# A hybrid decoder layer on eight cores: LayerNorm's last tile behind the first output residuals, two conv taps in the input stage, a closing norm in two wide multiplies, and the sums of phase ends put first

### Which function is being tuned?

```python
x = x + 0.5 * swiglu(rmsnorm(x, g1), w1g, w1u, w1d)
h = rmsnorm(x, gm)
z = h @ w_in + b_in
u = z[..., :C] * sigmoid(z[..., C:2*C])              # C = 512
c = depthwise_causal_conv(u_ext, w_dw, b_dw)         # 31 taps along the positions
c = silu(layernorm(c, ln_g, ln_b))
q = multiscale_pool(p_ext, pos0, w_pool, pool_scale) # windows 2, 4, 8, 16
x = x + concatenate([c, q]) @ w_out + b_out
x = x + 0.5 * swiglu(rmsnorm(x, g2), w2g, w2u, w2d)
y = rmsnorm(x, norm_final)
def swiglu(x, wg, wu, wd): return (silu(x @ wg) * (x @ wu)) @ wd   # 1024 -> 2816 -> 1024
```

### What does the change do?

- `KH` becomes (8, 10): for G = 1 the taps 8 and 9 of channel blocks 0 and 1 are gathered in `head` too and are given out in the input stage (`conv(14)` in place of `conv(10)` behind the last `z`). `out_phase(0)` gives out one tap at the chunks n = 1 and 5 only, no longer at n = 9 and 13.
- LayerNorm's last tile in `out_phase(1)`: VectorE does residual 0, product and scaling, residual 1, shift, residual 2 and so on. ScalarE does its Silu behind the second square. `copy_chunk` follows the residual by `CLAG` = 4 chunks; ScalarE makes the copy of chunk 0 behind the Silu.
- `down_phase`: the last two chunks of every down phase are reached with a lag of 1, so that the add of the last but one square stands ahead of the last normalises of that phase.
- Closing norm: ScalarE multiplies each chunk (d2, 1, 2, d) by the gain in place, behind its square. VectorE multiplies four chunks at once by the root, in two instructions of 128x1472, and two stores of four chunks each follow, one on ScalarE's queue and one on SP. For this the slots of (d2, 1, 1) and (d2, 1, 2) are laid out anew: chunk (d2, 1, 1, 7) stands in a buffer of the gate results and is loaded once the last gate and up unit is done.

```diff
...
 HMAX = 1104
...
 PEK = ((0, 0, 0, 0), (0, 0, 4, 4))
-KH = 8
+KH = (8, 10)
 LAG = 2
+CLAG = 4
 WARM = 72
...
 LN_AT = ({11: 0, 14: 1}, {9: 0, 11: 1, 13: 2})
...
             slot[ch] = NX + NXE + 2 + ch[3] - 6
...
         if ch[:2] == ("d2", 1):
-            room = list(range(NX, NX + NXE)) + [(count + i) % NX for i in range(NX)]
-            slot[ch] = room[(ch[2] * KC + ch[3]) % len(room)]
+            room = (range(NX, NX + NXE), (*range(KC, NX), NX + NXE + 1), range(KC))
+            slot[ch] = room[ch[2]][ch[3]]
             continue
...
             slot[ch] = count % NX
...
             return ch[0] != "n1"
...
         d_x = [sig(f"d_x{i}", [ch for ch in CHUNKS if SLOT[ch] == i and not pair_end(ch)], 16) for i in range(NX + NXE + 4)]
-        d_st = [sig(f"d_st{i}", [ch for ch in CHUNKS if SLOT[ch] == i and stored(ch)], 16) for i in range(NX + NXE + 4)]
+        d_st = [sig(f"d_st{i}", [ch for ch in CHUNKS if SLOT[ch] == i and stored(ch) and ch[:3] != ("d2", 1, 2)], 16) for i in range(NX + NXE + 4)]
         d_old = sig("d_old", range(2), 16)
...
                 if (kind, G) == ("out", 1):
...
                     xn_order = [ch for ch in xn_order if ch[:2] != ("out", 1)]
-                    for n, ch in enumerate(chunks("out", 1)):
-                        xn_order += [ch] if ch not in BY_ACT else []
+                    seq = chunks("out", 1)
+                    for n in range(len(seq) + CLAG):
+                        xn_order += [seq[n - CLAG]] if n >= CLAG and seq[n - CLAG] not in BY_ACT else []
                         xn_order += [late.pop(0)] if 1 <= n < 7 else []
...
                 xn_order += [("d2", 0, 0, d) for d in range(2)]
+        a_gf = sig("a_gf", range(KC))
+        v_y = sig("v_y", range(2))
+        d_y = [sig(f"d_y{i}", range(1), 16) for i in range(2)]
         v_const = sig("v_const", range(4))
...
         v_un = sig("v_un", [u for u in UNITS if u[0] != "z" or u[2] < 4])
...
             c += COL0[ch[1]] - NMETA
...
             e.dma_start(out=y[ch[3], :, c + skip:c + n], in_=xs(ch)[:, skip:n]).then_inc(d_st[SLOT[ch]].s, 16)
+        def quad(i):
+            return xc_all[:, i * 4 * 512:(i + 1) * 4 * 512].rearrange("p (d n) -> p d n", n=512)[:, :, 0:TILES[1][2][1]]
+        def store_quad(e, i):
+            c, n = TILES[1][2]
+            c += COL0[1] - NMETA
+            e.wait_ge(v_y.s, v_y.at(i))
+            e.dma_start(out=y[4 * i:4 * i + 4, :, c:c + n].rearrange("d p n -> p d n"), in_=quad(i)).then_inc(d_y[i].s, 16)
...
             return (v_gs.s, v_gs.at(u)) if is_deferred(u) else (a_g.s, a_g.at(u))
...
                 elif ANO[ch] >= NSQ:
...
                 e.activation(out=square_of(ch), in_=xs(ch), func=AF.Square).then_inc(a_sq.s, 1)
+                if ch in a_xn.value and ch not in (("out", 1, 0, 0), ("out", 1, 0, 1)):
+                    c0, N = cols(ch)
+                    e.activation(out=xT[1][:, ch[3], c0:c0 + N], in_=xs(ch), func=AF.Identity, scale=cc(C_G2 + ch[3])).then_inc(a_xn.s, 1)
+                if ch[:3] == ("d2", 1, 2):
+                    e.wait_ge(a_sq.s, a_sq.at(ch))
+                    e.activation(out=xs(ch), in_=xs(ch), func=AF.Identity, scale=cc(C_GF + ch[3])).then_inc(a_gf.s, 1)
+                if ch[0] in ("d1", "out"):
+                    store(e, ch)
+            def copy_late(ch):
                 if ch in a_xn.value:
...
                     e.activation(out=xT[1][:, ch[3], c0:c0 + N], in_=xs(ch), func=AF.Identity, scale=cc(C_G2 + ch[3])).then_inc(a_xn.s, 1)
-                if ch[0] in ("d1", "out"):
-                    store(e, ch)
...
                         ln_second(n)
...
             def out_phase(G):
-                if G == 1:
-                    ln_out(1, 2)
-                for ch in chunks("out", G):
+                for n, ch in enumerate(chunks("out", G)):
                     _, _, t, d = ch
                     square(ch)
+                    if (G, n) == (1, 1):
+                        ln_out(1, 2)
+                        for i in (0, 1):
+                            copy_late(("out", 1, 0, i))
                     if G == 1 and t == 0 and d >= 2:
...
                     if (G, t, d) == (1, 1, 1):
...
                     store_y(e, ("d2", 0, 1, i - 4))
...
             root(("d2", 1, 2))
-            for d in range(1, KC, 2):
-                store_y(e, ("d2", 1, 2, d))
+            store_quad(e, 0)
...
         def _(e):
...
                 for _ in range(min(count, len(pending["conv"]))):
...
                     Np = NP[G]
-                    early = c < 2 and k < KH
+                    early = c < 2 and k < KH[G]
                     acc = head[c][:, 0:Np] if early else c32[G][:, c, 0:Np]
-                    was = head[c][:, 0:Np] if c < 2 and k <= KH else acc
-                    if (c < 2 and k == KH) or (c >= 2 and k == 0):
+                    was = head[c][:, 0:Np] if c < 2 and k <= KH[G] else acc
+                    if (c < 2 and k == KH[G]) or (c >= 2 and k == 0):
                         e.wait_ge(pe_u.s, pe_u.at(z_units(G)[-1]))
...
                         e.wait_ge(v_un.s, v_un.at(("z", G, c, len(TILES[G]) - 1)))
...
                 elif n == 14:
...
                     ln_var(1, 2)
-                elif n == 15:
-                    ln_prod(1, 2)
-                    ln_scale(1, 2)
...
                 kind = f"d{f + 1}"
...
                 for n, ch in enumerate(seq):
...
                     residual(ch, ("d", f, G, t, d))
-                    lag = 1 if (kind, G) == ("d2", 1) and n >= len(seq) - 3 else LAG
+                    lag = 1 if n >= len(seq) - 2 else LAG
                     while added < n + 1 - lag:
...
                         added += 1
...
                 seq = chunks("out", G)
-                if G == 1:
-                    ln_shift(1, 2)
                 for n, ch in enumerate(seq):
...
                         add_square(seq[n - LAG])
-                    if ch in v_xn.value and G == 1:
-                        copy_chunk(ch)
+                    if G == 1 and n == 0:
+                        ln_prod(1, 2)
+                        ln_scale(1, 2)
+                    if G == 1 and n == 1:
+                        ln_shift(1, 2)
+                    if G == 1 and n >= CLAG and seq[n - CLAG] in v_xn.value:
+                        copy_chunk(seq[n - CLAG])
                     if G == 1 and 1 <= n < 7:
                         normalise(("d2", 0, 0, n + 1))
-                    if G == 0 and n in ((1, 5, 9, 13) if KH == 8 else (1, 5)):
+                    if G == 0 and n in (1, 5):
                         conv(1)
...
                         for i in (0,) if d == 4 else (2 * d - 9, 2 * d - 8):
...
                     add_square(ch)
...
                     normalise(("out", 0, 0, KC - 1))
+                else:
+                    for ch in seq[-CLAG:]:
+                        if ch in v_xn.value:
+                            copy_chunk(ch)
...
             e.memset(ones_ln[:, :], 1.0 / CC).then_inc(v_const.s, 1)
...
                     z(0, c, t)
...
                         conv(2)
-            conv(2 * KH - 8)
+            conv(2 * KH[0] - 8)
             conv(2)
             e.wait_ge(d_invc.s, d_invc.total())
-            e.wait_ge(v_cv.s, v_cv.at((0, 1, KH)))
+            e.wait_ge(v_cv.s, v_cv.at((0, 1, KH[0])))
             for i, (j, t) in enumerate(gu_order(0, 1)[3:]):
...
                 if i in (2, 5, 8, 11):
...
                         conv(1)
...
                 sample_new(m)
-            conv(2 * KH - 6)
+            conv(2 * KH[1] - 6)
             e.wait_ge(pe_u.s, pe_u.at(z_units(1)[-1]))
...
             out_phase(0)
-            e.wait_ge(v_cv.s, v_cv.at((1, 1, KH)))
+            e.wait_ge(v_cv.s, v_cv.at((1, 1, KH[1])))
             for i, (j, t) in enumerate(gu_order(1, 0)):
...
                     for d in range(4 * i - 4, 4 * i):
...
                 if 3 <= i < 3 + KC:
...
             down_phase(1, 1)
-            for d in range(KC):
-                normalise(("d2", 1, 2, d))
+            e.wait_ge(a_rs.s, a_rs.at(("d2", 1, 2)))
+            for i in range(2):
+                e.wait_ge(a_gf.s, a_gf.at(4 * i + 3))
+                e.tensor_tensor(out=quad(i), in0=quad(i), in1=rr[:, 0:TILES[1][2][1]].unsqueeze(1).broadcast_to([128, 4, TILES[1][2][1]]), op=ALU.mult).then_inc(v_y.s, 1)
...
         def _(e):
...
                 elif SLOT[ch] == NX:
...
                     e.wait_ge(v_cv.s, v_cv.at(conv_order[-1]))
-                if NX + NXE <= SLOT[ch] < NX + NXE + 2:
+                if ch[0] == "d2" and SLOT[ch] == NX + NXE + 1:
+                    e.wait_ge(v_un.s, v_un.at(gu_units(1, 1, ALLJ)[-1]))
+                elif NX + NXE <= SLOT[ch] < NX + NXE + 2:
                     e.wait_ge(v_un.s, v_un.at(("z", 1, 3, 2)))
...
                 if (kind, G) == ("n1", 0):
...
             e.wait_ge(v_dd.s, v_dd.at((1, 3)))
...
```

(5 more changed lines are left out.)

### What does the profiler show before the change?

One profiled execution on the slowest core, in us unless ns is written; L12 is line 12 of the kernel. 1 busy time (PEld: TensorE's weight loads), 2 busy tenths in 40 slices (PEclk: granted clock), 3 DMA queues, 4 the chain that ended last, 5 costly groups with the idle time before them and its releaser, 6 DMA issues.

```text
span 1174.0 us, 19354 instructions; the slowest of 8 cores (1170.5 to 1174.0 us)
## 1 busy us (share of the span) xinstructions
PE 1137.5 (97%) x6289; PEld 614.8 (52%) x6289; DVE 775.4 (66%) x1120; ACT 363.0 (31%) x629; POOL 82.9 (7%) x159
## 2 busy tenths in 40 slices
PE   6999999999999999999999999999989999999996
PEld 3444444444566666666653444444445666666663
DVE  3445555655999999655676989998366544443345
ACT  3323431143213111153644123111476422211121
POOL 1100000010000000001000000000000100000000
PEclk8999999999999999999998999999999999999998
DMA  8999764597444444139896944445328998444022
GB/s 202 172 192 181 156 140 135 108 200 151 74 71 73 72 73 72 60 100 180 139 250 162 214 82 75 78 74 90 54 89 259 189 212 184 73 72 73 1 72 103
DMA packets 63695, 145.42 MB, mean 124 GB/s; under 512 B 7760, under 2 KB 31312, under 8 KB 63568
## 3 DMA queue, kind: packets, MB, share of 16 engines
q0 software_dynamic: 22448, 80.91, 41.6%
q1 hardware_dynamic: 24304, 37.85, 12.0%
q10 hardware_dynamic: 16848, 25.44, 6.0%
HBM read 198.64 MB, written 27.65 MB: 193 GB/s over the span
## 4 chain that ended last, share of the span: by engine, by line
PE 90%; DVE 3%; DMA 3%; ACT 2%; issue 2%; SPq 0%; ACTq 0%; DVEq 0%
PE psu L567 29%; PE psg L562 28%; PE psd L616 27%; PE psd L655 4%; DMA sb_xc<-xh 2%; DVE sb_xa L1063 1%; PE pss L586 1%; DMA y<-sb_xc 1%; DMA sb_xc<-xr 0%; ACT sb_xa L886 0%; ACT L833 0%; PE psg L676 0%; PE psd L665 0%; PE psu L677 0%; DVE sb_xc L1063 0%
## 5 line engine op out<-in xcount | busy, mean ns | idle before, releaser
L616 PE MATMUL psd<-sb_h,sb_w 128*128 128x368 bf16 (+1 forms) x1760 | 319.7, 343 | 0.0
L616 PEld LDWEIGHTS psd<-sb_h,sb_w 128*128 128x128 bf16 x1760 | 172.2, 98 | 144.2
L1029 DVE TENSOR_TENSOR sb_h<-psu,sb_sg 128x368 bf16<-128x368 f32 (+1 forms) x220 | 131.9, 600 | 121.9 <-ACT sb_sg L771 68.5
L567 PE MATMUL psu<-sb_xb,sb_w 128*128 128x368 bf16 x1200 | 211.5, 319 | 0.4 <-ACT sb_sg L790 0.4
L562 PE MATMUL psg<-sb_xb,sb_w 128*128 128x368 bf16 x1200 | 211.5, 319 | 0.3 <-ACT sb_sg L788 0.3
L562 PE MATMUL psg<-sb_xa,sb_w 128*128 128x512 bf16 x800 | 192.9, 382 | 12.2 <-DMA sb_w<-wgu 5.2
L567 PE MATMUL psu<-sb_xa,sb_w 128*128 128x512 bf16 x800 | 191.6, 383 | 2.4 <-DVE sb_h L1029 2.3
L562 PEld LDWEIGHTS psg<-sb_xb,sb_w 128*128 128x128 bf16 x1200 | 117.3, 98 | 70.9 <-issue 0.9
L567 PEld LDWEIGHTS psu<-sb_xb,sb_w 128*128 128x128 bf16 x1200 | 117.3, 98 | 70.2 <-issue 0.7
L562 PEld LDWEIGHTS psg<-sb_xa,sb_w 128*128 128x128 bf16 x800 | 78.6, 98 | 110.3 <-issue 20.3
L567 PEld LDWEIGHTS psu<-sb_xa,sb_w 128*128 128x128 bf16 x800 | 78.5, 98 | 98.3 <-issue 6.2
(11 more groups left out here) (140 smaller groups left out, 688.0 us busy)
## 6 DMA issues: line engine op xcount, KB each, us to landing
sb_w<-wgu POOLq DMA_DIRECT2D x88, 512.0 KB, 10.9
sb_w<-wd POOLq DMA_DIRECT2D x44, 512.0 KB, 5.6
sb_xc<-x SPq DMA_DIRECT2D x48, 184.0 KB, 14.9
sb_xc<-xr SPq DMA_DIRECT2D x30, 256.0 KB, 14.9
xr<-sb_xc ACTq DMA_DIRECT2D x28, 256.0 KB, 2.6
...
```

The lines of the kernel that those rows point to most:

```text
L567: ins = e.matmul(psu[pair][:, 0:N], lhsT=gu_w(n, 1, kc), rhs=xT[G][:, kc, c0:c0 + N], start=(kc == 0), stop=(kc == KC - 1))
L616: ins = e.matmul(psd[DNO[x] % 2][:, 0:N], lhsT=flat_w(n0, flat), rhs=h[:, j, c0:c0 + N], start=(j == 0), stop=(j == JC - 1))
L1029: e.tensor_tensor(out=h[:, j, c0:c0 + N], in0=psu[UNIT_NO[u] % 2][:, 0:N], in1=sg_t[k][:, 0:N], op=ALU.mult).then_inc(v_un.s, 1)
```

### How long did it take before?

| what | value |
|---|---|
| median of 3 runs | 1175.68 us (1175.52 to 1336.1) |
| time of the profiled execution | 1175.56 us |
| its span, slowest core (core 5) | 1174.0 us |
| spans of the eight cores | 1170.5 to 1174.0 us |
| granted TensorE clock of the cores, mean | 0.986 to 0.990 |
| TensorE busy | 1137.5 us |
| VectorE busy | 775.4 us |
| ScalarE busy | 363.0 us |

### Did it help?

About level: a run takes 0.35% less time than it did.

The changed kernel takes 1172.23 us (median of 8 runs, 1171.07 to 1174.41) against 1177.08 for the kernel before on the same chip (median of 8). The ratio is 0.9965, 95% interval 0.9954 to 0.9977: faster by 4.1 us, with 2.7 to 5.4 us inside the interval. The forecast of 1174.0 us stood for 1.6 us less than before; the direction was right, and the size is 2.6 times what I gave it. The profiled execution took 1171.52 us, its span 1170.0 us on core 5.

A forecast was written before the change was run, and what follows sets the result against it. TensorE was taken as the bound, busy 1137.5 of 1174.0 us, leaving only its waits and lower clock. From 1175.56 us: E -0.3, A -0.9, B with C -2.0, F +1.6 gave 1174.0 us; range 1170.8 to 1177.4 us.

The forecast's parts named there:

- B: Start of second output phase, 873 to 892 us: LayerNorm's last tile behind first residuals splits TensorE's 3.5 us wait; with C -2.0 us.
- C: Second output phase, 892 to 906 us: DMA's store and load chain leaves 2.0 us of B's gain, bounds 0 and 3.3.
- E: Second feed-forward input stage, 253 to 269 us: sums ahead of normalises, mostly moved to other waits; -0.3 us, bounds -0.5 and 0.
- A: First gate unit, 628 to 650 us: two taps moved to the input stage, clock falls again; -0.9 us, bounds -2.6 and +0.3.
- rival 1: Clock stays up in B and DMA follows in C: -3.3 us; 1172.7 us, or 1171.0 with A's clock up; chance 0.15.
- The tap's part: Before the first gate unit: the tap ahead of eight normalises goes, 1.22 us off, 0.87 us against TensorE's 0.35 us lateness.
- the entry delay: First output phase: more taps ahead of its first residual make TensorE lose 0.35 us.
- F: End, from 1162 us: closing norm in two wide multiplies and stores, first byte leaves later; +1.6 us, bounds +0.7 and +2.6.
- the second: Rival: stretched DMA landing takes back B's gain in C and F costs its bound, +2.6 us; 1177.0 us, chance 0.17.
- the fourth: Rival: stall in second output phase only split, clock falls over longer stretch; B with C -0.4 us, 1175.6 us, chance 0.15.
- the third: Rival: big transfers are better at the closing stores, so F is +0.1 us; 1172.5 us, chance 0.11.

The follow-up runs named there:

- e8: Changed kernel with eight small normalises in the closing norm but still two stores of 736 KB; ratio to the kernel before 0.9957, end 13.36 us.
- e1: Changed kernel with the closing norm as before: eight normalises, eight stores of 184 KB, no scaling on ScalarE; ratio to the kernel before 0.9959, end 12.57 us.
- e12: Changed kernel with eight small normalises, eight 184 KB stores, and SP waiting last for the last tile's landings; ratio to the kernel before 0.9946, end 11.52 us.

### Why was the forecast right in direction and too small?

**B was right in mechanism; its term was sized from the wrong branch.** The order on VectorE, the two waits and the 11.5 us came as written. I gave "3.1 us earlier if the clock stays up, 1.5 us if it falls once", could not decide, and took 2.0 us for B with C. Measured are 3.0 us up to group 8 and 3.3 us over the phase: here the clock stayed up on every core in every kernel with this order. What I had in hand did not decide it: in E a wait of 1.69 us had passed without a fall, but in A it had fallen after a row of short waits.

**C: DMA followed.** I took off 1 us for stretched landings. Store and load took 11.6 us in place of 11.35, so the bound of 3.3 us was the answer, and rival 1 had it. The clock fell in this part too, on 24 of 96 cores with the new order against 8 of 16 with the old one: C is where the phase's spread of 1.8 us between equal kernels comes from. The clock is not all of it: in the ten kernels with equal code the 19 cores whose clock fell there took 39.0 to 41.6 us for the phase, the other 61 took 36.9 to 40.2. DMA is busy for 0.9 and more of that time on nearly all cores, so it stays soft.

**A: the step "so I expect it to fall again: no further gain" failed.** The tap's part was right: the last normalise comes 29.03 us after the third output group (605.43 to 634.46 us), as forecast, and the entry delay is 0.40 us against 0.35. But the clock no longer fell on every core: 40 of 88. The mean of A's stretch is 2.2 us shorter, where I had 1.22, so A as a whole gave 1.8 us instead of 0.9. I had treated the clock as either falling or not; at this place, with equal waits, it is a matter of chance per core as far as these runs show, and its expected value belonged in the sum.

**E: right in kind, 0.54 us instead of 0.3,** just outside its bound of 0.5: no row that I read priced the hole in VectorE's stream.

**F: right in kind, its +1.6 was too much, by two terms.** The first byte came 1.9 us later, a little more than the 1.65 reckoned. DMA then took 4.0 us instead of 4.3. By the Trainium skill, "DMA: Bandwidth & Descriptors", section "Rules for kernel authors", small transfers should be coalesced. The runs agree on the rate (4.3, 4.2, 4.1 us for eight, four and two stores), but 0.2 us of rate stands against 1.6 us of waiting for the half to be ready (e8 against e1), so the largest transfer is the wrong one at the end of this program. The term that I had missed altogether is SP's list of waits: 0.7 us came off behind the last byte (1.7 to 1.0), where the new signals stand near its end; for the changed kernel itself this is argued from its records and not tried alone. e12 shows the size of such a list, 1.05 us on the form of e1, and needs neither wide operations nor big stores for it; the same edit on the kernel before, whose slots lie otherwise, was not tried.

**The rest.** The later copies, the stores behind the four Silu, the two taps fewer in the later down phase and the nine late loads cost nothing to be seen: 247.47 and 247.54 us in the phases behind. Of the rivals, the second (DMA landing takes all back) and the fourth (the clock falls over a longer stretch) did not happen; the first did for B and, on about half the cores, for A; the third had the sign of DMA's rate right and its weight wrong. The parts, with the means for A and B, add up to -0.54 + 0.40 - 2.2 - 3.3 + 0.94 = -4.7 us, and the mean spans differ by 4.7 as well.
